# Recurrent branch over slots 0, 3, 6, 8, its convolutions one at a time

**Profile.** How to read it: one execution, slowest core, us unless ns; L and a number is a source line. 1 busy time by engine, 2 the same in 40 slices (tenths; PEclk the granted TensorE clock), 3 DMA queues, 4 the chain that set the end, 5 groups by cost and what they waited for, 6 DMA issues and landing times.

```text
span 1503.1 us, 21753 instructions
## 1 busy us (share of the span) xinstructions
PE 1379.9 (92%) x8864; PEld 1001.5 (67%) x8864; DVE 742.6 (49%) x1226; ACT 413.0 (27%) x443; POOL 0.2 (0%) x4
## 2 busy tenths in 40 slices
PE   4788998999999999989989979869999988999886
PEld 1245776788888889989989979853443443434433
DVE  3645347865666637674755666572222222313315
ACT  2423246654432323322423333230000000000001
POOL 0000000000000000000000000000000000000000
PEclk9889999999999999989989989979999999999999
DMA  9789645555563378766757675508999999999992
GB/s 341 305 335 401 267 196 224 225 224 224 225 224 113 112 290 350 269 241 238 271 196 281 248 308 174 191 1 342 421 421 421 421 420 420 421 421 421 421 421 117
DMA packets 59582, 434.43 MB, mean 289 GB/s; under 512 B 6624, under 2 KB 6688, under 8 KB 7456
## 3 DMA queue, kind: packets, MB, share of 16 engines
q1 hardware_dynamic: 58176, 421.55, 71.2%
q10 hardware_dynamic: 1312, 11.50, 1.9%
HBM read 430.93 MB, written 2.10 MB: 288 GB/s over the span
## 4 chain that ended last, share of the span: by engine, by line
PE 74%; DMA 11%; DVE 7%; ACT 4%; issue 3%; ACTq 0%; SPq 0%; DVEq 0%
PE ps L425 73%; DMA ring<-w_exp 7%; DMA norm_x<-ctx_t 2%; DMA lru_m<-w_exp 2%; DMA ring<-w_ada 1%; DVE ring_r L1297 1%; DVE kvx L1794 1%; ACT arena L1060 0%; PE ps L646 0%; PE ps L448 0%; DVE kvx L1818 0%; ACT arena L943 0%; DVE arena L1397 0%; DVE arena L1394 0%; DVE norm_x L1315 0%
## 5 line engine op out<-in xcount | busy, mean ns | idle before, releaser
L425 PE MATMUL ps<-norm_x_r,ring_r 128*128 128x256 f32 x1408 | 408.7, 290 | 19.5 <-DVE spec_r L1579 7.8
L425 PEld LDWEIGHTS ps<-norm_x_r,ring_r 128*128 128x128 f32 x1408 | 274.8, 195 | 24.3 <-issue 15.4
L425 PE MATMUL ps<-norm_x_r,arena_r 128*128 128x256 f32 (+1 forms) x1120 | 241.4, 295 | 5.9 <-issue 5.9
L425 PEld LDWEIGHTS ps<-norm_x_r,arena_r 128*128 128x128 f32 x1120 | 188.9, 197 | 9.0 <-issue 6.5
L1549 DVE TENSOR_TENSOR ring_r<-ring,arena_r 128x2048 fp32r<-128x2048 f32 x52 | 118.9, 2290 | 137.6 <-ACT arena_r L1131 114.2
L425 PE MATMUL ps<-norm_x_r,spare_r 128*128 128x256 f32 x736 | 139.9, 283 | 0.0
L1131 ACT ACTIVATE arena_r<-ring 128x2048 fp32r<-128x2048 f32 x42 | 80.2, 1912 | 170.6 <-PE ps L425 162.5
L425 PE MATMUL ps<-ring,arena 128*64 128x512 f32 x512 | 116.0, 597 | 7.8 <-ACT arena L1205 4.6
L425 PEld LDWEIGHTS ps<-norm_x_r,spare_r 128*128 128x128 f32 x736 | 117.0, 192 | 0.6 <-issue 0.5
L425 PE MATMUL ps<-arena_r,proj_r 128*128 128x256 f32 (+1 forms) x576 | 108.3, 296 | 4.8 <-DVE kvx L1794 4.8
L425 PEld LDWEIGHTS ps<-arena_r,proj_r 128*128 128x128 f32 x576 | 85.8, 192 | 27.2 <-issue 19.5
(11 more groups left out here) (293 smaller groups left out, 2109.5 us busy)
## 6 DMA issues: line engine op xcount, KB each, us to landing
ring<-w_exp SPq DMA_DIRECT2D x128, 1024.0 KB, 21.4
ring<-w_in SPq DMA_DIRECT2D x80, 1024.0 KB, 4.8
ring<-w_ada SPq DMA_DIRECT2D x72, 1024.0 KB, 9.4
norm_x<-w_exp SPq DMA_DIRECT2D x32, 1024.0 KB, 19.0
ring<-w_br SPq DMA_DIRECT2D x16, 1024.0 KB, 4.8
ring<-w_out SPq DMA_DIRECT2D x16, 1024.0 KB, 4.8
con<-w_exp SPq DMA_DIRECT2D x16, 1024.0 KB, 19.9
lru_m<-w_exp SPq DMA_DIRECT2D x16, 1024.0 KB, 21.9
```

The source lines that it names most:

```text
L425: return pe.matmul(o, l, r, start=start, stop=stop, **kw)
```

**Starting point.**

| | us |
|---|---|
| median of three runs (1500.89 to 1507.58) | 1503.95 |
| the profiled execution, its own time | 1504.93 |
| its span | 1503.1 |
| TensorE busy, whole span | 1379.9 |
| VectorE busy, whole span | 742.6 |
| ScalarE busy, whole span | 413.0 |
| 205 to 296 us (slots 0 to 9): TensorE busy, of 91 | 82.45 |
| same stretch: VectorE busy | 69.69 |
| same stretch: ScalarE busy | 69.08 |
| same stretch: TensorE idle behind the panel copies L1112, two times, longest 5.2 | 6.9 |
| 330 to 430 us: TensorE busy, of 100 | 100.00 |

**Task.**

```python
def dwconv(u, w, b):                      # 4 taps along tokens, per channel
    ...
def rg_lru_bidir(xc, wa, ba, wx, bx, lam, h0_f, h0_b):
    xf = xc.astype(F32)
    for d, (h0, rev) in enumerate(((h0_f, False), (h0_b, True))):
        r = jax.nn.sigmoid(blockdiag(xf, wa[d]) + ba[d])
        i = jax.nn.sigmoid(blockdiag(xf, wx[d]) + bx[d])
        log_a = -LRU_C * r * jax.nn.softplus(-lam[d])
        b = jnp.sqrt(-jnp.expm1(2.0 * log_a)) * (i * xf)
        outs.append(linear_scan(jnp.exp(log_a), b, h0, rev))
    return outs[0], outs[1]
...
hf_l, hb_l = rg_lru_bidir(dwconv(xr_l, ...), *lru_p, hf_c[:, -1], hb_c[:, 0])
o_lru = jax.nn.gelu(y_l) * (hf_l + hb_l)
```

**Modification.** The recurrent blocks start at slots 0, 3, 6, 8 instead of 0, 2, 5, 7. VectorE does a block's products one slot after its start (before: in the same slot) and its scans two slots after (before: one); ScalarE's square roots come two slots after instead of one, and ahead of the next block's gates in a slot that has both. Only the first convolution is done ahead of the panels; each other one follows the products of the block before it. In a slot that has both, VectorE's rotations now stand ahead of the recurrent work. The rotations' slots are unchanged, and a semaphore `conv_ready` counts the convolutions.

```diff
-LRU_SLOTS = (0, 2, 5, 7)
+LRU_SLOTS = (0, 3, 6, 8)
 ROTATE_SLOTS = {9: (0,), 10: (1, 2), 11: (3, 4)}
...
             def lru_gates(c):
...
-                pe.wait_ge(lru_in, c + 1)
+                pe.wait_ge(conv_ready, c + 1)
...
                 if n == 19:
-                    act.wait_ge(lru_in, CT)
+                    act.wait_ge(conv_ready, CT)
...
             def lru(c):
                 if c:
-                    act.wait_ge(lru_in, CT + c)
+                    act.wait_ge(lru_in, c)
...
             def weave_mixers(slot):
+                if slot - 2 in LRU_SLOTS:
+                    lru_scale(LRU_SLOTS.index(slot - 2))
                 if slot in LRU_SLOTS:
                     lru(LRU_SLOTS.index(slot))
-                if slot - 1 in LRU_SLOTS:
-                    lru_scale(LRU_SLOTS.index(slot - 1))
...
-            for c in range(CT):
+            def lru_conv(c):
...
-                ....then_inc(lru_in, 1)
+                ....then_inc(conv_ready, 1)
+
+            lru_conv(0)
 
             def lru(c):
-                if c == 0:
-                    dve.wait_ge(lru_in, CT)
+                dve.wait_ge(conv_ready, c + 1)
...
             def weave_mixers(slot):
                 if slot % 5 == 0:
                     ada_add(A_NAR - 1 + slot // 5)
-                if slot in LRU_SLOTS:
-                    lru(LRU_SLOTS.index(slot))
-                if slot - 1 in LRU_SLOTS:
-                    lru_scan(LRU_SLOTS.index(slot - 1))
                 for u in ROTATE_SLOTS.get(slot, ()):
                     rotate(u)
+                if slot - 2 in LRU_SLOTS:
+                    lru_scan(LRU_SLOTS.index(slot - 2))
+                if slot - 1 in LRU_SLOTS:
+                    c = LRU_SLOTS.index(slot - 1)
+                    lru(c)
+                    if c + 1 < CT:
+                        lru_conv(c + 1)
```

More of the change, by code:

```diff
@@ L272, in build @@
             kv_dve kv_act nar_first nar_second
-            lam_exp lam_ready lru_in lru_mm lru_gate lru_tanh lru_exp lru_var lru_root gelu_ready
+            lam_exp lam_ready conv_ready lru_in lru_mm lru_gate lru_tanh lru_exp lru_var lru_root gelu_ready
             rot_mm rot_used vt_mm vt_copied
@@ L288, in build @@
          kv_dve, kv_act, nar_first, nar_second,
-         lam_exp, lam_ready, lru_in, lru_mm, lru_gate, lru_tanh, lru_exp, lru_var, lru_root, gelu_ready,
+         lam_exp, lam_ready, conv_ready, lru_in, lru_mm, lru_gate, lru_tanh, lru_exp, lru_var, lru_root, gelu_ready,
          rot_mm, rot_used, vt_mm, vt_copied,
@@ L1386, in _ @@
                 step.done(dve.scalar_tensor_tensor(out=y[:, :, 1:T], in0=x[:, :, 0:T - 1], scalar=w(1), in1=y[:, :, 1:T], op0=ALU.mult, op1=ALU.add))
-                dve.scalar_tensor_tensor(out=y[:, :, 0:T - 1], in0=x[:, :, 1:T], scalar=w(3), in1=y[:, :, 0:T - 1], op0=ALU.mult, op1=ALU.add).then_inc(lru_in, 1)
+                dve.scalar_tensor_tensor(out=y[:, :, 0:T - 1], in0=x[:, :, 1:T], scalar=w(3), in1=y[:, :, 0:T - 1], op0=ALU.mult, op1=ALU.add).then_inc(conv_ready, 1)
+            lru_conv(0)
             def lru(c):
-                if c == 0:
-                    dve.wait_ge(lru_in, CT)
+                dve.wait_ge(conv_ready, c + 1)
                 for d in range(2):
@@ L1411, in lru_scan @@
                 dve.tensor_tensor(xc[:, c, 0:T], lT[0][:, T:2 * T], lT[1][:, T:2 * T], ALU.add).then_inc(lru_in, 1)
-                dve.wait_ge(lru_in, CT + c + 1)
+                dve.wait_ge(lru_in, c + 1)
             def rotate(u):
```

**Forecast.** The prediction took in-order programs on ScalarE and VectorE to hold back a nearly saturated TensorE at the narrow panels. Values turned later, +16, and a lowered clock, +2, gave 1504 + 18 = 1522 us, range 1508 to 1532.

**After the run.** New time over old: 1.0112, so slower.

The change made the kernel slower: 1520.9 us median (1518.43 to 1524.61, four runs) against 1504.34 us, a ratio of 1.0112 (95% interval 1.0082 to 1.0143). That is +16.6 us by the medians. The profiled execution of after took 1518.43 us, with a span of 1516.6 us.

A forecast was written before the change was run, and what follows sets the result against it.

The forecast's parts named there:

- taking the convolutions from ahead of the panels gains little: Ahead of the narrow panels: removing three convolutions, 2.8 us each, gains little, as they cost TensorE almost nothing there.
- only the convolution is new in a step: VectorE, one recurrent step: products 4.1 us, convolution 2.8, weight split 2.4, scan 4.6; only the convolution is new.
- the first panel's copy stays as late as before or 0.6 us later: ScalarE's first narrow panel copy: ends near 249.8 us, as late as before or 0.6 us later.
- The strongest counter-case: First panel copy: splits and convolutions slip into VectorE's idle time, removing the 5.2 us idle; near 1496 us; faster 6%.
- the second panel's copy slips by 10 us: Second panel: TensorE waits 5.7 us for the last convolution; copy 298, third panel starts about 10 us later than 288.
- the values are turned 16 us later: Last products and scan (8.7 us) among VectorE's rotations: TensorE turns the values about 327 us instead of 310.6, +16.
- a lowered clock adds 2 us on top: TensorE: two or three idle stretches of 3 to 6 us lower the clock again, +2 us.
- nothing behind gives the delay back: Behind the values' turning: TensorE is saturated for 100 us, so none of the delay is recovered.
- ScalarE's gate functions at 6.5 us: Each recurrent step: ScalarE's gate functions take about 6.5 us and still wait for VectorE's scan.

**Why the prediction was right.**

**Direction and size.** The prediction was 1522 us (1508 to 1532), slower with 87%; measured were 1520.9 us, 16.6 us over before, where 18 were forecast. In time the interval of the ratio reaches from 12 to 22 us, which does not tell 16 from 18; the positions in the profiled executions do. They are counted from the first convolution of each run.

**The main cause, as the runs show it.** The recurrent branch is one chain: scans on VectorE release the next block's sigmoids on ScalarE, its exponentials release the products, and so on, four blocks through one set of tiles. Between scan and scan each engine's program also has weight splits and panel copies, in fixed order. The change put more of them, and a convolution, between the links: the three rounds from one block's first sigmoid to the next took 20.7, 22.0 and 17.0 us before and take 25.3, 25.8 and 22.2 us. In the last of them the 5.2 us are a convolution of 2.9, a high split of 1.8, and 0.6 of the exponentials. The copy of the second narrow panel, for which TensorE waits, comes 9.8 us later. The last block's products and scans fall among VectorE's rotations, after the last of which TensorE turns (transposes) the values; that costs 6.5 us more; sum 16.3 us.

With products, scans and square roots put back to their old slots the kernel took 1511.7 us, with the blocks back at slots 0, 2, 5, 7 it took 1512.45 us, with all convolutions back ahead of the panels 1515.07 us, so no single part carries the loss. Moving only products, scans and square roots later, with old slots and convolutions, took 1505.21 us (1.0010 of before, 0.9997 to 1.0023). Of the 6.5 us behind the second copy, 3.3 were there with the later steps and the old slots (26.6 us from that copy to the values, 23.3 before); all four kernels with blocks at 0, 3, 6, 8 took 29.2 to 29.8 us there.

**That taking the convolutions from ahead of the panels gains little.** Right. TensorE's wait for the first convolution is 0.9 us before and after, and before it waited there for none of the other three.

**That only the convolution is new in a step.** True of VectorE's work between a block's products and its scan, not of the round: the high split of 1.8 us and its low split now stand ahead of the products too. The prediction reckoned them in when it followed the order (products from 279 to 283), so its time was not off by it. With the convolutions put back ahead of the panels 7.9 of the 16.3 us came back at the values, not all.

**That the first panel's copy stays as late as before or 0.6 us later.** Right: 35.9 us after the first convolution against 35.4. The strongest counter-case, an earlier copy and no 5.2 us idle, did not come about with the whole change (the longest idle behind a panel copy was 5.6 us). It is real with products, scans and square roots moved later and nothing else changed: first copy at 33.5 us, longest wait 3.3 us. Even there the values came 2.4 us later than before.

**That the second panel's copy slips by 10 us through the order of splits, products, last convolution and scan.** Right: +9.8 us. TensorE was forecast to wait 5.7 us for the last convolution and waited 7.0; the convolution ended where forecast, TensorE was ready earlier. That wait was not a cost by itself: with the last convolution moved into VectorE's idle time the wait vanished, the copy came 3.2 us sooner, and the kernel still took 1520.35 us.

**That the values are turned 16 us later.** Right: 16.3 us. The prediction had 327 us where before had 310.6; measured, counted from before's first convolution, are 326.8.

**That a lowered clock adds 2 us on top.** This term of the sum was mis-sized: behind the 16.3 us it measured about 0.1 us. The clock did fall (0.55 of full from 280 to 290 us; its levels are 2.4 and 1.2 GHz), and the 617 matmuls from the first convolution to the values took 4.8 us longer. But they ran slowly while VectorE and ScalarE held the next release: the last block's fourth sigmoid waited 0.2 us for TensorE, and the panel copy behind the slow matmuls waited for the exponentials. So the loss was 16.3 us at the values and 16.4 at the sixth panel's copy. How much of the 16.3 us a full clock would have saved no run isolates. The clock counts where TensorE comes out of an idle stretch into work that nothing else limits: with the convolutions put back ahead of the panels it idled 4.4 us ahead of the values, the clock was 0.75 over 10 us from there, and 2.2 us more were lost by the sixth copy.

The Trainium skill, page "TensorE: Matmul & The Clock Gate", section "What's actually happening", says that the array's clock is throttled by default and that activity releases it. The rows agree: the clock was 0.55 over the 10 us in which TensorE's 7.0 us wait for the last convolution ended, and 1.00 from 290 to 300, with TensorE at work again.

**That nothing behind gives the delay back.** Right: TensorE was busy 100.00 of the 100 us from 345 to 445, and the sixth panel's copy is as late as the values (16.4 and 16.3 us).

The prediction took ScalarE's gate functions at 6.5 us, which contains one change of function table. In the trace that is 1.28 us (start 243.57), the tanh ahead of it ends at 243.55, and the exponential follows the load within 0.02 us. The page "ScalarE: Activation LUTs" of the Trainium skill, section "What ACT_TABLE_LOAD costs", has about 1283 ns for the load, which agrees, and about 1380 ns of draining beside it, which these rows do not show. The measurement decides; by that page's figure, as an estimate, each round would have been reckoned 1.4 us longer.

**What to carry to other kernels.**

In a chain that alternates between two in-order engines, the length of a round is everything that either program has between receive and send, so moving a step "one slot later" puts that slot's other work into the round. What idle time the round had takes some of it up: moving only products, scans and square roots later turned the values 2.4 us later and showed no clear loss in time, while the whole change turned them 16.3 us later. Before spreading such a chain, add up its round in both orders and find which engine's copy or release the bound engine waits for. Judge a wait by what follows it: when TensorE's 7.0 us wait was removed here, its other waits grew by 4.6 us in sum, and the time stayed within its scatter.

**What the runs showed of the hardware.**

After an idle stretch of 2.9 us ahead of the values TensorE kept a granted clock of 1.00 over the next 10 us; after one of 4.4 us it had 0.75 (all convolutions back ahead of the panels) and 0.83 (last convolution moved). The three rows are the 10 us from the values' turning with the whole change, then those of the two other kernels in that order:

```profile
324.28:334.28 10.00, 10.00 (x76) 8.16 (x80) 6.02 (x12) 1.97 (x5) 0.00 (x0) 1.00 0.24 79
318.00:328.00 10.00, 9.54 (x57) 8.51 (x58) 5.63 (x10) 1.00 (x3) 0.00 (x0) 0.75 0.03 12
324.00:334.00 10.00, 9.20 (x59) 8.16 (x60) 5.84 (x11) 1.00 (x3) 0.00 (x0) 0.83 0.07 29
```

The part ahead of the change ends at 209.1 to 213.9 us in the eight profiled executions, a scatter of 4.8 us with identical instructions. Differences of a few us between spans mean nothing until positions are counted from a common instruction.
